# Half of the x tiles transposed by DMA instead of by TensorE

**Profile.** The page is one execution under the profiler, slowest core; times in us unless marked ns, Lnnn a source line. Parts: engine busy times, 40 slices in busy tenths (PEclk is TensorE's granted clock), DMA queues, the critical chain, the costliest instruction groups (busy, mean ns, idle before and its releaser), DMA issues.

```text
span 753.8 us, 11297 instructions; the slowest of 8 cores (748.2 to 753.8 us)
## 1 busy us (share of the span) xinstructions
PE 723.4 (96%) x3972; PEld 333.4 (44%) x3972; DVE 272.2 (36%) x451; ACT 233.0 (31%) x483; POOL 95.8 (13%) x171
## 2 busy tenths in 40 slices
PE   4988989999999999999999999999999999999995
PEld 2443434444444554444444444444444444444442
DVE  4246622356555883121212144443212121213333
ACT  5544623463335753111111142222111111112111
POOL 4300000001002323122211100000111111000000
PEclk9999999999999999999999999999999999999998
DMA  8997877145214999977765521112455545301111
GB/s 225 193 215 152 165 156 173 30 87 99 39 32 68 200 157 200 146 112 113 122 102 84 73 40 57 57 56 78 71 76 84 75 70 79 57 1 57 56 57 56
DMA packets 38536, 74.78 MB, mean 99 GB/s; under 512 B 4417, under 2 KB 14785, under 8 KB 38482
## 3 DMA queue, kind: packets, MB, share of 16 engines
q0 software_dynamic: 21600, 44.57, 37.7%
q1 hardware_dynamic: 16882, 29.50, 14.2%
HBM read 99.70 MB, written 10.53 MB: 146 GB/s over the span
## 4 chain that ended last, share of the span: by engine, by line
PE 87%; DMA 6%; ACT 2%; DVE 2%; issue 1%; SPq 1%; ACTq 0%; DVEq 0%
PE bank L351 55%; PE bank L581 20%; PE bank L538 7%; DMA sb_y<-x 3%; PE bank L415 2%; DMA gd<-sb_gt 1%; PE bank L507 1%; PE bank L358 1%; DMA sb_g4mem<-gd 1%; ACT sb_zb L613 1%; SPq L326 1%; ACT L619 1%; DVE sb_zb L795 1%; DVE sb_gt L821 0%; DVE sb_xnT L805 0%
## 5 line engine op out<-in xcount | busy, mean ns | idle before, releaser
L351 PE MATMUL bank<-sb_xn2T,sb_wr 128*128 128x512 bf16 x1408 | 304.2, 379 | 0.0
L351 PEld LDWEIGHTS bank<-sb_xn2T,sb_wr 128*128 128x128 bf16 x1408 | 137.8, 98 | 166.1
L581 PE MATMUL bank<-sb_w_down,sb_actb 128*128 128x512 bf16 x704 | 153.4, 379 | 0.0
L979 DVE TENSOR_TENSOR sb_actb<-bank,sb_sring 128x512 bf16<-128x512 f32 x88 | 60.8, 691 | 237.2 <-PE bank L351 236.4
L760 ACT ACTIVATE sb_sring<-bank 128x512 f32<-128x512 f32 x88 | 52.5, 597 | 243.2 <-PE bank L351 243.1
L581 PEld LDWEIGHTS bank<-sb_w_down,sb_actb 128*128 128x128 bf16 x704 | 68.6, 98 | 81.4
L351 PE MATMUL bank<-sb_xnT,sb_wr 128*128 128x512 bf16 (+1 forms) x448 | 87.6, 349 | 1.8 <-DVE sb_y L929 1.8
L351 PE MATMUL bank<-sb_xnT,sb_w_out 128*128 128x512 bf16 x256 | 60.9, 390 | 1.2 <-DVE sb_xnT L805 1.2
L351 PEld LDWEIGHTS bank<-sb_xnT,sb_wr 128*128 128x128 bf16 x448 | 38.6, 97 | 48.5 <-issue 5.0
L225 POOL DMA_DIRECT2D sb_wr<-w_gate x44 | 23.2, 528 | 279.7 <-PE bank L351 279.7
L538 PE MATMUL bank<-sb_w_out,sb_y 128*128 128x512 bf16 x256 | 56.9, 379 | 0.1
(11 more groups left out here) (92 smaller groups left out, 457.7 us busy)
## 6 DMA issues: line engine op xcount, KB each, us to landing
sb_wr<-w_gate POOLq DMA_DIRECT2D x44, 256.0 KB, 4.2
sb_wr<-w_up POOLq DMA_DIRECT2D x44, 256.0 KB, 4.7
sb_g4mem<-gd SPq DMA_DIRECT2D x64, 135.0 KB, 4.4
sb_y<-x SPq DMA_DIRECT2D x16, 512.0 KB, 8.1
sb_h<-x POOLq DMA_DIRECT2D x16, 512.0 KB, 7.3
out<-sb_h SPq DMA_DIRECT2D x16, 512.0 KB, 2.6
sb_w_down<-w_down POOLq DMA_DIRECT2D x22, 256.0 KB, 6.8
sb_wr<-w_in POOLq DMA_DIRECT2D x12, 256.0 KB, 5.3
```

The costliest lines, as they stand in the source:

```text
L351: mm = pe.matmul(bank[:, 0:ncol], w[:, k, :], src[:, k, col0:col0 + ncol], start=(k == 0), stop=(k == KD - 1))
L581: mm = pe.matmul(banks[bank_d(g) + dh][:, :], actb[:, f, j * 128:(j + 1) * 128], w_down[:, f, dh * 512:(dh + 1) * 512], start=(f == 0), st ...
L979: dve.tensor_tensor(out=actb[:, f, t2 * 512:(t2 + 1) * 512], in0=bank_u(n)[:, :], in1=sring[n % 2][:, :], op=ALU.mult).then_inc(s_act, 1)
```

**Starting point.**

| | us |
|---|---|
| median of 3 runs | 758.0 (753.72 to 759.58) |
| the profiled execution | 755.36 |
| its span on the slowest core | 753.8 |
| TensorE busy | 723.4 (96%) |
| VectorE busy | 272.2 (36%) |
| ScalarE busy | 233.0 (31%) |
| issue to landing, read of g, 135 KB (median) | 4.4 |
| issue to landing, load of an x tile, 512 KB (median) | 8.1 |

**Computes.**

```python
def rms_norm(x, g):
    y = x * lax.rsqrt(jnp.mean(x * x, axis=-1, keepdims=True) + RMS_EPS)
    return y * g

def mixer(xn, w_in, conv_a_w, conv_b_w, conv_b_bias, ln_b_gain, ln_b_bias, w_out):
    h = jnp.einsum("btd,de->bte", xn, w_in)
    b_gate, c_gate, h_a, glu_val, glu_gate = jnp.split(h, [512, 1024, 1536, 2048], axis=-1)
    y_a = b_gate * causal_depthwise_conv(c_gate * h_a, conv_a_w)            # 3 taps
    g = glu_val * jax.nn.sigmoid(glu_gate)
    z = causal_depthwise_conv(g, conv_b_w) + conv_b_bias                    # 31 taps
    y_b = jax.nn.silu(layer_norm(z, ln_b_gain, ln_b_bias))
    return jnp.einsum("bte,ed->btd", jnp.concatenate([y_a, y_b], axis=-1), w_out)

# block: h = [meta; x];  h += rms_norm(mixer(rms_norm(h)));  h += rms_norm(swiglu(rms_norm(h)))
```

**Patch.** Tiles 0 to 7 stay as they are. For tiles 8 to 15 SyncE issues one transposing DMA each, from the bf16 tile `xn_x` to its 128 columns of `xnT`, after the write of g, the read of g and the load of x of the step. TensorE's transposes and VectorE's copies of these tiles are gone, and TensorE waits for the DMAs' semaphores ahead of steps 8 and 12. VectorE waits for the DMA that read a buffer before it writes the buffer again.

```diff
+    d_xt = [sem("d_xt%d" % i) for i in range(4)]
...
+        def x_transpose(i):
+            sp.wait_ge(s_xn, i + 2)
+            c0 = NMETA + i * 128
+            sp.dma_start_transpose(out=xnT[:, :, c0:c0 + 128], in_=xn_x[i % 4]).then_inc(d_xt[i % 4], 16)
+
         for m in range(NU):
             write_g(m)
             if m >= 1:
                 read_g(m - 1)
 
             if m < 8:
                 load_x(8 + m)
+
+            for t in range(2, NG):
+                if m == X_AT[t] + 1:
+                    x_transpose(4 * t)
+                    x_transpose(4 * t + 1)
+                if m == X_AT[t] + 2:
+                    x_transpose(4 * t + 2)
+                    x_transpose(4 * t + 3)
...
         for m in range(NU):
             cc, tg = m % 4, m // 4
-            if cc == 0:
+            if cc == 0 and tg < 2:
                 pe.wait_ge(s_xT, 4 * tg + 5)
+            elif cc == 0:
+                for i in range(4):
+                    pe.wait_ge(d_xt[i], 16 * (tg - 1))
...
-            for t in range(1, NG):
-                if m == X_AT[t] + 2:
-                    x_tr(4 * t + 1)
-                    x_tr(4 * t + 2)
-                if m == X_AT[t] + 3 and t >= 2:
-                    x_tr(4 * t + 3)
-                    x_tr(4 * t + 4)
+            if m == X_AT[1] + 2:
+                x_tr(5)
+                x_tr(6)
...
-            if i >= 4:
+            if i >= 12:
+                dve.wait_ge(d_xt[i % 4], 16)
+            elif i >= 4:
                 dve.wait_ge(s_xtr, n - 3)
...
-                if m == X_AT[t] + 2:
-                    x_copy(4 * t + 1)
-                    x_copy(4 * t + 2)
-                if m == (X_AT[t] + 2 if t == 1 else X_AT[t] + 3):
-                    x_copy(4 * t + 3)
-                    x_copy(4 * t + 4)
+            if m == X_AT[1] + 2:
+                for n in range(5, 9):
+                    x_copy(n)
```

**After the run.** New time over old: 1.0225, so slower.

The changed kernel took 772.81 us (median of 4 runs, 771.93 to 774.84), the kernel before 756.54 us beside it: 16.3 us less. The ratio of the runs is 1.0225, 95% interval 1.0184 to 1.0266: it is slower, and whether by more than 2% stays open. Now and then half of the cores run at a lower clock and an execution takes far longer; the ratios leave such executions out.

What follows compares the result with a forecast made beforehand. TensorE and the DMA queues together were taken to set the time, the queues with little to spare. Late tiles summed to about +9 us, or +12 with reads of g held up: 770 us forecast, range 757 to 806.

Steps and rivals of the forecast that it cites:

- The gain: Between groups of x tiles: 64 TensorE transposes (about 4.3 us) and eight VectorE copies removed, winning 2 to 4 us at most.
- The first wait: Ahead of step 8: tiles 10 and 11 there at about 82 us, projections that started at 72.78 us about 9 us later.
- The second group: Ahead of step 12: tiles 14 and 15 landed near 109 us, against 100.1 us before; the sum stays near +9 us.
- the upper end of its range: On SyncE's queue: 806 us, for transposes that take SyncE or the DMA engines several times 1.5 us.
- The strongest way to the other side: Transposes beside the loads land within 5 us of issue, tiles 10 and 11 at 73 us, TensorE time won: 754 us.

**Why the prediction was right in sign, and where its sum fell short.**

The forecast was 770 us; the kernel took 772.81 us, 16.3 us over the kernel before. The main cause of the loss: eight DMAs that TensorE must wait for were put on SyncE's queue, which in this stretch carries the write and read of g and the loads of x in one order, each soon awaited. That queue had no slack. Before the change TensorE's own waits there ended with a read of g, 2.03 and 2.21 us, and SyncE's queue alone had 78.4% of the time of the 16 DMA engines between 60 and 85 us. Three kernels show it:

- With transposes of an eighth of the size in the same places and with the same waits, and with TensorE's own transposes kept, the kernel was already 1.5% slower (interval 0.9 to 2.1%), of 2.25% for the full change.
- With the full transposes in the same places, TensorE's own kept and TensorE waiting for none of the DMAs, it was 1.6% slower: the reads of g behind them came late, and the convolutions waited 3.75, 2.33 and 6.13 us for g.
- With all transposes moved ahead of the reads it was 1.7% slower, with no wait for a tile and waits of 8.40 and 10.97 us for g.

Whichever DMA goes last is late. On top of the waits comes the clock of TensorE, which was low behind them: 16 matmuls took 5.80 and 6.03 us, not 3.63.

Point by point:

- **The gain.** The forecast was that the 64 transposes taken off TensorE, about 4.3 us, would win 2 to 4 us at most. By its own rule that transposes ahead of a wait for g win nothing, two runs of 16 pieces (1.06 us each) drop out, and 2.2 us are left, not up to 4. Nothing was won that can be seen: the convolution ahead of step 8 started at 69.21 us, before at 69.27, as its wait for g grew from 2.03 to 4.63 us. Behind it TensorE stood still for 8.8 us, and in the next group for 4.8 us.
- **The first wait.** Forecast: tiles 10 and 11 issued behind the load of x at 67.67 us, there at 82 us, and step 8 late by 9 us. Measured: step 8 starts at 81.35 us, 8.6 us late. The price of 1.5 us of the DMA engines per tile was about right too (1.65 measured). But that 82 was met is in part luck, as two errors cancelled. The pair was issued from 73.02 to 78.91 us, over 5 us later than forecast, since the pair ahead of it had held SyncE for 5.8 us; and it landed 8.3 us after its issue began, not 14.3. The sum also took volume for the reason. With 32 KB in place of 256 KB step 8 still started at 78.18 us, 5.4 of the 8.6 us late, so the place in the queue made most of it.
- **The second group: the step that failed.** The forecast was tiles 14 and 15 issued near 104 us and landed near 109, so that the sum would stay near +9, or +12 with reads of g held up. They were issued at 109.2 to 112.7 us, and step 12 started at 115.03. This term was mis-sized: 4.2 us of start on top of the first group's delay and 2.4 us of slower matmuls, against 0 to 3 us. The forecast had 3 us for late reads of g, and none for SyncE being held while it issues a transpose; it named that only for the upper end of its range. By its working the write of g ahead of this pair would be issued at 91.79 + 9 = 100.8 us. It was issued at 106.56 us, because the first pair of the group held SyncE from 101.27 to 106.47 us. A pair held it for 3.5 to 5.9 us; where the queue is quiet one transpose takes 1.3 us. And the forecast read the second group as an echo of the first; with the second group alone by DMA the kernel took 764.08 us against 755.3, 8.8 us of its own.
- **The clock.** The forecast had no term for it. After the waits 16 matmuls took 5.80 and 6.03 us where they had taken 3.63. Over the first of these stretches, behind 8.79 us of standing still, the granted clock was 0.61, mostly the level of 1.2 GHz; before, in the same step, it was 1.00, that is 2.4 GHz. With idle matmuls in the waits in the profiled execution seven of the eight cores ran the 16 matmuls of both steps in about 3.6 us, and from step 8 to the end of the phase they needed 52.7 us, not 56.3 (means). So the clock costs some 3.6 us on these cores. The slowest core had the low clock again at step 12 (6.32 us), and the time of the kernel, 773.92 us at a ratio of 1.0203, was not told apart from the changed kernel's.
- **The strongest way to the other side** was transposes that land within 5 us. They did so with a quiet queue (median 3.3 us), not in the stretch where they were needed (median 6.6 us).

On the form of the DMA the Trainium skill, page "Advanced Engine Details and Errata", section "X-Bar Transpose (TRN2)", says that transposing DMAs are as fast as regular ones. The times agree: plain copies of the same tiles gave a ratio of 1.0215, transposes 1.0225. The trace differs in the issue, 0.6 us for a plain copy of 256-byte pieces and 1.2 us at the least for a transpose.

What stays open: whether the transposes on another engine's queue, ScalarE's for one, would leave the reads of g alone; it was not tried. Traffic of other queues of the same core is no explanation for the first group: between 60 and 85 us SyncE's queue had 90.6% of the DMA engines' time in the changed kernel, and no other queue moved data on the slowest core. Between 95 and 116 us GpSimd's weight loads had 30.1%, and what they add to the second wait was not separated.

**What to carry to other kernels.**

Before work is moved from a busy engine to a DMA, find the queue that it will share, and ask which of TensorE's waits that queue ends today. If there is one, however short, expect what these runs showed: what was put before the awaited transfer delayed it, and what was put behind it was late itself. A landing time is to be taken from the loaded stretch, not from a quiet one, and a saving of 4 us of engine time did not pay for round trips of 6 us that TensorE had to await. Where the time is that of the slowest core, look at the other cores too before a term is called worthless: the price of the clock showed on seven of them.

**What the runs showed of the hardware.**

- Many small pieces on a queue held up the next issue. Behind two plain copies in 256-byte pieces a write that takes 0.34 us elsewhere held SyncE for 3.63 and 4.43 us; behind copies in 1 KB pieces it took 0.70 and 0.60 us. Yet the last copy did not land sooner: step 8, which waits for it, started at 79.72 us with the small pieces and at 82.89 with the long ones.
- A transposing DMA of 256 KB held SyncE for 1.22 to 1.33 us in a quiet queue and for up to 4.39 us in a loaded one.
- In a loaded stretch size told little about the landing time: 6.2 us for 32 KB, 6.6 us for 256 KB (medians of the slowest cores; over all cores 3.6 to 7.1 and 5.1 to 6.6). The order on the queue told more: 256 KB transposes took 4.6 us where they were issued ahead of the read of g. In a quiet stretch 256 KB took 3.3 us.
- Idle matmuls of 128x512 put into a wait took 0.23 us each (10 in 2.32 us). The mean of 379 ns in the page's groups is the time that one is under way, not what one more costs.
